# Value projection spread through the heads, GLA queries ahead of the gates' product, and a reordered layer norm

**Trace summary.** How to read it: one execution, slowest core, us unless ns; L and a number is a source line. 1 busy time by engine, 2 the same in 40 slices (tenths; PEclk the granted TensorE clock), 3 DMA queues, 4 the chain that set the end, 5 groups by cost and what they waited for, 6 DMA issues and landing times.

```text
span 1115.6 us, 20267 instructions
## 1 busy us (share of the span) xinstructions
PE 1056.9 (95%) x7901; PEld 980.8 (88%) x7901; DVE 722.0 (65%) x1127; ACT 554.9 (50%) x956; POOL 224.9 (20%) x248
## 2 busy tenths in 40 slices
PE   5999988999999899999999999989996999999998
PEld 5577677999999697889999999978874999999998
DVE  4785777776754657768565655666769765655654
ACT  2223555554453675527454544655447764544453
POOL 0110002233311021012333310141210223332102
PEclk9999989999999999999999999989999999999999
DMA  9972464567566353504555456644430265544651
GB/s 351 401 274 76 151 228 150 170 226 265 160 174 192 124 179 139 212 1 147 193 188 181 149 157 189 230 145 158 147 139 18 76 227 180 196 143 143 204 190 39
DMA packets 183556, 192.78 MB, mean 173 GB/s; under 512 B 5881, under 2 KB 143394, under 8 KB 183490
## 3 DMA queue, kind: packets, MB, share of 16 engines
q1 hardware_dynamic: 182480, 191.15, 50.8%
q0 software_dynamic: 144, 0.52, 0.2%
q10 hardware_dynamic: 866, 0.21, 0.1%
HBM read 190.83 MB, written 1.05 MB: 172 GB/s over the span
## 4 chain that ended last, share of the span: by engine, by line
PE 54%; DVE 5%; ACT 3%; issue 2%; POOL 1%; POOLq 0%; ACTq 0%
PE gemm L2047 17%; PE gemm L2049 17%; PE gemm L2048 16%; DVE wlo L1361 1%; PE aux L2522 1%; ACT whi L874 1%; DVE neg_max L2000 1%; PE aux L2578 1%; PE aux L2572 1%; DVE d_p L2016 1%; DVE state L1913 0%; DVE g_b L1867 0%; ACT ohi L1110 0%; ACT om L1112 0%; ACT d_p L1316 0%
## 5 line engine op out<-in xcount | busy, mean ns | idle before, releaser
L1361 DVE TENSOR_TENSOR wlo<-raw,whi 128x1024 fp32r<-128x1024 f32 (+2 forms) x324 | 369.2, 1184 | 77.9 <-ACT whi L874 77.4
L2047 PE MATMUL gemm<-ohi,whi 128*128 128x256 f32 x1376 | 388.8, 283 | 1.5 <-DVE wlo L1361 1.3
L2048 PE MATMUL gemm<-olo,whi 128*128 128x256 f32 x1376 | 385.8, 280 | 0.0
L2049 PE MATMUL gemm<-ohi,wlo 128*128 128x256 f32 x1376 | 384.3, 279 | 0.0
L874 ACT ACTIVATE whi<-raw 128x1024 fp32r<-128x1024 f32 (+2 forms) x324 | 288.7, 956 | 65.7 <-PE gemm L2049 51.0
L2047 PEld LDWEIGHTS gemm<-ohi,whi 128*128 128x128 f32 x1376 | 259.7, 189 | 4.9 <-issue 2.5
L2048 PEld LDWEIGHTS gemm<-olo,whi 128*128 128x128 f32 x1376 | 259.9, 189 | 0.6 <-issue 0.5
L2049 PEld LDWEIGHTS gemm<-ohi,wlo 128*128 128x128 f32 x1376 | 259.8, 189 | 0.0
L2049 PE MATMUL gemm<-acthi,wlo 128*128 128x256 f32 x528 | 147.8, 280 | 0.0
L2047 PE MATMUL gemm<-acthi,whi 128*128 128x256 f32 x528 | 147.5, 279 | 0.0
L2048 PE MATMUL gemm<-actlo,whi 128*128 128x256 f32 x528 | 147.3, 279 | 0.0
(11 more groups left out here) (364 smaller groups left out, 1515.7 us busy)
## 6 DMA issues: line engine op xcount, KB each, us to landing
raw<-in_ffn_w_in SPq DMA_DIRECT2D x44, 1024.0 KB, 6.1
raw<-in_ffn_w_out SPq DMA_DIRECT2D x32, 704.0 KB, 5.7
part<-in_w_ada SPq DMA_DIRECT2D x32, 512.0 KB, 10.6
raw<-in_gla_w_in SPq DMA_DIRECT2D x6, 2048.0 KB, 7.7
raw<-in_diff_w_in SPq DMA_DIRECT2D x6, 2048.0 KB, 7.7
raw<-in_w_gate SPq DMA_DIRECT2D x11, 1024.0 KB, 6.3
raw<-in_w_up SPq DMA_DIRECT2D x11, 1024.0 KB, 8.5
raw<-in_w_down SPq DMA_DIRECT2D x16, 704.0 KB, 5.4
```

The costliest lines, as they stand in the source:

```text
L1361: dve.tensor_tensor(wlo[hslot][:, q * w:(q + 1) * w], raw[slot][:, q * w:(q + 1) * w], whi[hslot][:, q * w:(q + 1) * w].bitcast(F32), ALU. ...
L2047: pe.matmul(dst, st_hi, mv_hi, start=start, stop=False)
L2048: pe.matmul(dst, st_hi, mv_lo, start=False, stop=False)
L2049: return pe.matmul(dst, st_lo, mv_hi, start=False, stop=stop_)
```

**Old kernel.**

| what | value |
|---|---|
| time, median of 3 runs | 1120.56 us (1120.24 to 1121.69) |
| time of the profiled execution | 1117.48 us |
| span of the profile | 1115.6 us |
| TensorE busy | 1056.9 us (95%) |
| VectorE busy | 722.0 us (65%) |
| ScalarE busy | 554.9 us (50%) |
| GpSimd busy | 224.9 us (20%) |
| mean granted TensorE clock | 0.987 |

**Task.**

```
x = layer_norm(a*x + g1*mixer(x)); x = layer_norm(a*x + g2*swiglu(x))      # block 1
for i in (0, 1):                                                           # block 2
    hn = rms_norm(h, norm_mix[i])
    mix = gla_mixer(hn) if i == 0 else diff_attn_mixer(hn)
    h = h + mix; h = h + swiglu_2(rms_norm(h)); h = h + sigmoid(rms_norm(h) @ wg) * (p[i] @ wp)

def gla_mixer(h):
    q, k, v, r, zf, zb = split(h @ w_in)        # 512, 512, 1024, 1024, 16, 16 columns
    la_f = log_sigmoid(zf @ w_gate_f + b_gate_f) / 16      # and la_b from zb
    ...                                         # chunks of 64, both directions

def diff_attn_mixer(h):
    q, k, v = split(h @ w_in)                   # 1024 columns each, 8 heads
    q, k = rope(rms_norm(q)), rope(rms_norm(k))
    for head in range(8):
        s = einsum('tqd,tkd->tqk', q, k) / 8    # t = 0, 1
        pr = softmax(s)
        o = (pr[0] - lam * pr[1]) @ v           # 256 x 128
    return (rms_norm(o) * 0.36) @ w_out
```

**Change tried.** Three parts. (1) The value projection of the differential stage is cut into 64 steps of three 256-column products, four quarters of 16 steps; quarter 0 runs ahead of the heads, the other 48 steps lie in the eight heads, six in each, ahead of that head's transposes. The splits of the second value slab and of the first output slab move into the heads as well, and the product with the values is put ahead of the value steps, on one bank. (2) In GLA the query projection runs first, k by k over its four tiles as operands come; the gates' product, the statistics and the gate products follow, two warming products go, and VectorE takes the sum of squares that GpSimd made. (3) In the layer norm ScalarE squares the mean straight from PSUM, VectorE centres tiles 0 and 1 singly, computes the first output tile itself and starts on the first low part sooner.

```diff
@@ tiles, order of the wide phases
-        d_v, d_o = sb("d_v", 2048, at=U + 4096), sb("d_o", 2048, at=U + 6144)
+        d_v, d_o = sb("d_v", 2048, at=U + 4096), sb("d_o", 2048, at=place["ohi"])
+        VALUE_BANKS = (G[3], X[3], X[1], X[3])
-        WIDE = ("gate_up0", "out1", "out2")
+        WIDE = ("gate_up0", "gla_q", "out1", "out2")
@@ ScalarE: layer norm
-                me.next(mean_ready)
-                me.did(act.activation(sq_sum[:, :], mean[:, :], ACT.Square), mean_squared)
+                me.next(mean_done)
+                me.seen(mean_done)
+                me.did(act.activation(sq_sum[:, :], X[0][:, 0:T], ACT.Square, scale=1.0 / D), mean_squared)
...
-                    me.did(act.activation(tl(om, t), tl(res, t), ACT.Identity, bias=b[:, t:t + 1], scale=g[:, t:t + 1]),
-                           om_ready)
+                    if t:
+                        me.did(act.activation(tl(om, t), tl(res, t), ACT.Identity, bias=b[:, t:t + 1],
+                                              scale=g[:, t:t + 1]), om_ready)
@@ ScalarE: GLA
-            gemm("gla_q")
+            for q in range(3):
+                ahead(PH["gla_q"], At(0), q)
             root(X[0], T + 2, 1.0 / D, 1, rstd[:, :])
+            ahead(PH["gla_q"], At(0), 3)
             gemm("gla_k")
@@ ScalarE: differential stage
-            gemm("diff_v", evac(v_dst(d_v), v_ready, v_scale))
+            VALUES, OUT2 = (PH["diff_v"], At(0)), (PH["diff_v"], At(1))
+
+            def take_values(j):
+
+                wait(act, tile_done, PH["diff_v"].tile0 + j + 1)
+                bank = VALUE_BANKS[j]
+                for tt in range(TT):
+                    ins = act.activation(d_v[:, tt * D + 256 * j:tt * D + 256 * (j + 1)], bank[:, tt * 256:(tt + 1) * 256],
+                                         ACT.Copy, scale=v_scale(tt))
+                me.did(ins, v_ready)
+
+            for q in range(4):
+                ahead(*VALUES, q)
+            take_values(0)
...
+                if i in (2, 5, 7):
+                    take_values({2: 1, 5: 2, 7: 3}[i])
+                if 3 <= i <= 6:
+                    ahead(*OUT2, i - 3)
@@ VectorE: layer norm
-                me.link(dve.tensor_scalar(rstd[:, 0:T], rstd[:, 0:T], 0.0, EPS1, ALU.max, ALU.add), var_ready)
-                center(0)
-                center(2)
+                me.did(dve.tensor_scalar(rstd[:, 0:T], rstd[:, 0:T], 0.0, EPS1, ALU.max, ALU.add), var_ready)
+                me.link(dve.tensor_scalar(mean[:, :], X[0][:, 0:T], 1.0 / D, None, ALU.mult), mean_ready)
+                center(0, 1)
+                center(1, 1)
                 me.next(sd_ready)
                 me.again(centered)
                 wait(dve, tile_done, PH["out0" if n == 0 else "down0"].tile0 + 8)
                 scale(0, 1)
+                me.again(normed)
+                me.link(dve.tensor_scalar(tl(om, 0), tl(res, 0), g[:, 0:1], b[:, 0:1], ALU.mult, ALU.add))
                 scale(1, 1)
+                rest_alone(0)
+                center(2)
+                me.again(centered)
                 scale(2, 2)
-                rest(0)
@@ VectorE: GLA
-            for q in range(4):
+            SQUARED = 4
+            for t in range(1, KT):
+                dve.wait_ge(sq_ready, SQUARED + t + 1)
+                me.link(dve.tensor_tensor(sq_sum[:, :], tl(sq, 0) if t == 1 else sq_sum[:, :], tl(sq, t), ALU.add),
+                        gla_summed if t == KT - 1 else None)
+            for q in range(3):
                 low(PH["gla_k"], At(0), q)
...
+            low(PH["gla_k"], At(0), 3)
@@ VectorE: differential stage
-            gemm("diff_v", None, lambda at, t: turn(6 + t) if at.i == 0 else None)
+            VALUES, OUT2 = (PH["diff_v"], At(1)), (PH["out2"], At(0))
+            low(*VALUES, 0)
+            low(*VALUES, 1)
+            turn(6)
+            turn(7)
...
+                if i in (0, 1):
+                    low(*VALUES, 2 + i)
+                if 3 <= i <= 6:
+                    low(*OUT2, i - 3)
@@ TensorE: GLA
+            gemm("gla_q", dve_read, olo_from=start)
             ph = PH["gla_z"]
...
-                pe.wait_ge(olo_ready, start + k + 1)
...
-            gemm("gla_q", dve_read, after=lambda at, t: stats(tok=True) if t == 2 else None)
-            keep_warm(X[2], 2)
+            stats(tok=True, summed=gla_summed)
@@ TensorE: differential stage
-            gemm("diff_v", v_ready, shape="token", operand=(dhi, xlo), after=lambda at, t: partners(6 + t) if at.i == 0 else None)
-            pe.wait_ge(qk_ready, 8)
-            pe.wait_ge(v_ready, 8)
+
+            def value_steps(first, last):
+
+                for n in range(first, last):
+                    j, tt, k = n // (TT * KT), n // KT % TT, n % KT
+                    ph = PH["diff_v"]
+                    if n % (2 * TT * KT) == 0:
+                        pe.wait_ge(lo_ready, 4 * (ph.j0 + j // 2 + 1))
+                    bank = VALUE_BANKS[j]
+                    if n % (TT * KT) == 0:
+                        banks.claim(bank, v_ready)
+                    hi, lo = (slab_view(ph, b[(ph.j0 + j // 2) % 2], "token")[:, k, 256 * (j % 2):256 * (j % 2 + 1)]
+                              for b in (whi, wlo))
+                    ins = three(bank[:, tt * 256:(tt + 1) * 256], *[tl(b, k)[:, tt * P:(tt + 1) * P] for b in (dhi, xlo)],
+                                hi, lo, k == 0, k == KT - 1)
+                    if n % (TT * KT) == TT * KT - 1:
+                        ins.then_inc(tile_done, 1)
+
+            value_steps(0, 8)
+            partners(6)
+            partners(7)
+            value_steps(8, 16)
+
             def scores(i):
 
+                pe.wait_ge(qk_ready, 5 + i // 2)
...
             for i in range(NH + 2):
                 if i + 1 < NH:
                     scores(i + 1)
+                if i >= 2:
+                    h = i - 2
+                    banks.claim(X[2], mixed_ready)
+                    me.next(pt_ready)
...
+                if i < NH:
+                    value_steps(16 + 6 * i, 22 + 6 * i)
+                if i in (6, 8):
+                    group_stats((i // 2 - 3,), ones[:, :], d_nsq, X[1:2])
                 if 1 <= i <= NH:
```

More of the change, by code:

```diff
@@ L409, in build @@
         sq_ready, stat_done, sd_ready = sem("sq_ready"), sem("stat_done"), sem("sd_ready")
-        squares_summed = sem("squares_summed")
+        squares_summed, gla_summed = sem("squares_summed"), sem("gla_summed")
         mean_done, mean_ready, mean_squared, centered, normed, res_ready = (
@@ L728, in skip_squares @@
                 me.seen(sq_ready, SQ_BEFORE[name])
[L730 to L738, removed]
             def add_square(m, a0, slots, parity, n=None):
@@ L808, in _ @@
             skip_squares("gla_z")
-            sum_squares()
+            me.seen(sq_ready, KT)
             pool.wait_ge(z_ready, 1)
@@ L1220, in _, with silu_half @@
             gemm("gla_r")
-            for d in range(2):
+            def silu_half(d):
                 act.wait_ge(r_ready, 4 * (d + 1))
                 me.did(act.activation(tl(g_r, 4 * d, 4), tl(g_r, 4 * d, 4), ACT.Silu), r_act)
-            log_exp()
+            silu_half(0)
             def gated_square(h):
@@ L1234, in _ @@
                 if h == 0:
+                    silu_half(1)
+                    log_exp()
                     wait(act, tile_done, PH["gla_r"].tile0 + 8)
@@ L1324, in _ @@
                     me.next(trans_done)
+                    if i == 1:
+                        act.wait_ge(qk_ready, 8)
                     if i >= 3:
@@ L1675, in layer_norm, with center @@
                 me.again(dve_read)
[L1676 to L1680, removed]
+                def center(t, k=2):
+                    me.did(dve.tensor_tensor(v3(tl(res, t, k), k), v3(tl(res, t, k), k), bc(mean[:, :], k),
                                              ALU.subtract), centered)
@@ L1690, in rest, with rest_alone @@
                     me.did(low_part(t, tl(om, t), ohi, olo), olo_ready)
-                me.next(mean_done)
+                def rest_alone(t):
+                    me.next(ohi_ready)
+                    me.did(low_part(t, tl(om, t), ohi, olo), olo_ready)
+                g, b = (fold[:, 0:8], fold[:, 8:16]) if n == 0 else (fold[:, 32:40], fold[:, 40:48])
+                me.next(mean_done, 2)
                 me.next(mean_squared)
                 me.link(dve.tensor_tensor(rstd[:, 0:T], X[1][:, 0:T], sq_sum[:, :], ALU.subtract))
-                me.link(dve.tensor_scalar(rstd[:, 0:T], rstd[:, 0:T], 0.0, EPS1, ALU.max, ALU.add), var_ready)
-                center(0)
-                center(2)
+                me.did(dve.tensor_scalar(rstd[:, 0:T], rstd[:, 0:T], 0.0, EPS1, ALU.max, ALU.add), var_ready)
+                me.link(dve.tensor_scalar(mean[:, :], X[0][:, 0:T], 1.0 / D, None, ALU.mult), mean_ready)
+                center(0, 1)
+                center(1, 1)
                 me.next(sd_ready)
@@ L2004, in _ @@
                            max_ready)
```

(28 more changed lines are left out.)

**Estimate beforehand.** The prediction took TensorE as alternating between limit and idling in the differential stage, full with the value projection, then partly idle in the heads. Gains of 7 + 4 + 0.9, about 12 us, gave 1108.5 us, range 1103 to 1114.

**Outcome.** The kernel now needs 1.1% more time.

The changed kernel takes 1132.8 us (median of 4 runs, 1129.1 to 1137.04) against 1120.7 us (1120.24 to 1121.69): the ratio is 1.0113, 95% interval 1.0076 to 1.015. It is about 12 us slower where 12 us less was forecast. The profiled execution took 1134.82 us, its span is 1132.9 us, and the mean granted clock is 0.977 instead of 0.987.

The account below looks back on a forecast made before the run.

Parts of the forecast that it names:

- 7 in the differential heads: Differential stage: heads start about 16.7 us earlier but last 9.4 us longer, gain about 7 us.
- 4 in GLA with the second layer norm: GLA: query projection first lets gate products start near 400.5 instead of 404.4; about 4 us, shorter second layer norm included.
- 0.9 in the first: First layer norm: one step less and half-width centring give 0.9 us.
- the sum for the heads: Differential heads: TensorE 39.3 us, VectorE some 36, plus filling, draining and waits, estimated 44 us instead of 34.6.
- a flat allowance for waits: Differential heads: filling, draining and waits between engines, included in the 44 us without a separate figure.
- The other terms: Differential heads: start about 16.7 us earlier, TensorE work 39.3 us, VectorE some 36 us.
- The rival: Head loop: three-engine ring pays value steps and splits in full, 1124 us with lowered GLA clock; slower given 0.03.
- The rival's 54 us: Differential heads: 8 heads x (3.5 + 2.1 + 1.2) us, eating all of the 16.7 us won.
- the other two parts: GLA with the second layer norm, about 4 us, and the first layer norm, 0.9 us.
- A chance of 3 in 100 for a slower kernel: Whole kernel: slower given 0.03, within 0.2% 0.03, faster by over 0.2% 0.94.
- 3.9 forecast: GLA: gate products start near 400.5 instead of 404.4.
- TensorE's idle time before them: GLA: TensorE idles before the gate products because the root comes late; no size given.

Follow-up runs that it names:

- the first three experiments: Changed kernel with four low parts one step later, 1113.39 us; with value product behind transposes, 1121.12 us; with differential stage taken back, 1117.13 us.
- the last: Changed kernel with three products of ones put before the product with the values in head steps 3 to 6: 1130.65 us, ratio 1.009.

**Why the prediction was wrong.**

Forecast were 1108.5 us (1103 to 1114) and a gain of 12 us: 7 in the differential heads, 4 in GLA with the second layer norm, 0.9 in the first. Measured were 1132.8 us, a loss of 12.

- **Main cause.** Four quarters of the next weight slab are split inside four heads, high part on ScalarE behind the copy of the transposes, low part on VectorE ahead of the next head's maxima and of the copy of a head's output. The changed order on TensorE has the product with the values, which needs that copy because its result has a single PSUM bank, ahead of the value steps and of the transposes. So the transposes of one head wait for the splits that wait for the transposes of the head before: about 11 us in each of four heads (43.1 us in all) instead of 4.7. With the four low parts alone moved one head step later, behind that step's maxima, copy and softmax difference, the kernel took 1113.4 us instead of 1132.8, and these four steps 19.9 us. The stage grew by 17.5 us in the trace (118.8 to 136.3 us); with that one move it shrank by 5.2 us.
- **The step that failed** is the sum for the heads: TensorE's work of 39.3 us, VectorE's of 36 and a flat allowance for waits gave 44 us, where the heads took 68.1. The other terms held: the heads began 16.9 us sooner (16.7 forecast), VectorE was busy for 36.7 us, and with the low parts moved TensorE was busy for 40.2 us and the heads took 45.5. What was wrong is that the allowance covered the waits. Busy sums of the engines bound a loop from below only. What sets its time is the longest way round through programs that each run in order, and with the splits that way is 8.3 us a head at full clock. ScalarE was not in the sum at all: four high parts of about 1 us and three evacuations of 0.8 us raised its work from 24.2 to 30.5 us, and the high parts lie on the way round in each of the four heads, an evacuation in one. It could have been walked through in the diff: transposes, copy, high part, low part, maxima and copy of the output, with durations of 0.4 to 1.3 us and about 5 us together in the trace of the kernel before, then the product with the values (1.0 us) and eighteen value products (2.1 us).
- **The rival** named in the prediction was a ring of 3.5 + 2.1 + 1.2 us in each of eight heads, and 1124 us. That a ring would close over the value steps and a split was right; its members and its size were not. Its 3.5 us are VectorE's old round of maxima, scaling, difference and copy. The measured ring leaves scaling and difference out, and has ScalarE's copy and high part and the product with the values in it. It closes only in the four heads that follow a split of this slab, but there it took 11 us, not 6.8. The rival's 54 us are 3 us more than 34.6 + 16.7, so that 1124 us supposed besides that the whole 4.9 us forecast for the other two parts were lost. A chance of 3 in 100 for a slower kernel was too small; the diff showed every link of the ring. With the product with the values put back behind the transposes, a ring of 7.1 us was left and the kernel took 1121.1 us. Whether two banks for that product, as in the kernel before, would open the ring was not run.
- **The clock made it worse.** In the ring TensorE stands idle 3.6 to 4.6 us in each head, and the granted clock fell from 1.00 to 0.69 and 0.84 over these stretches, partly at 1.2 instead of 2.4 GHz: the product with the values took 2.07 us instead of 1.06. The Trainium skill, "TensorE: Matmul & The Clock Gate", Part 1, describes a gate that passes half of the pulses until activity releases it; the trace agrees, as that product took twice as long behind the idle time. With three of the four waits filled by products of constants, those steps fell from 11.0, 10.7 and 11.5 us to 8.3, 8.3 and 9.9 us, at a clock of 1.00. Of the 23 us that the four steps lost against the kernel with the low parts moved, some 8 are thus the clock's (6.6 measured, and 1.6 for the fourth step, an estimate from its 9.9 us and the 8.3 us of a filled one) and 15 the ring's; with the low parts moved no clock was lost.
- **GLA** was sized rightly in its first part: with the query projection ahead of the gates' product, the gate products start 3.6 us sooner after the layer norm's first sum (24.8 instead of 28.4 us), for 3.9 forecast. TensorE's idle time before them, 2.2 us, had been foreseen; that the clock may fall behind it had no price in the sum. In two of five profiles with this order it did not fall, and GLA with the second layer norm gave 5.1 and 5.2 us; in three it did, and they gave 2.0 to 2.2. So the 4 us forecast lie between the two, which is in part luck: 1.5 us less waiting at the first GLA head (0.7 instead of 2.2 us), where one of ScalarE's two silus and a table load moved behind the copy of the first keys, had not been foreseen. With the layer norm and GLA parts alone the kernel took 1117.1 us, 3.4 us less than before.
- **The first layer norm** gave about what was forecast: from its last statistic to the first product of the next phase 5.05 us (186.69 to 191.74) instead of 5.82 us (181.97 to 187.79), 0.8 us for 0.9 forecast. The clock was lowered in both stretches (0.55 from 185 to 190 us in the changed kernel, 0.67 from 180 to 185 us before), so how much of the 0.8 us is the new order is not shown.
- **Without the ring** the differential stage gave 5.2 us, not 7: the heads took 45.5 instead of 44 us, and from their end to the first product of the second output slab it is 0.9 us more than before (14.3 instead of 13.4 us). TensorE then waits for ScalarE in the last heads, 4.1 us in four pieces, as ScalarE evacuates value quarters and splits a slab between its exponentials.

**What to carry to other kernels.**

When work of a later stage is slotted into a pipelined loop over several engines, write down each engine's order of one iteration and follow the waits until they come back to where they began; the longest such way sets the loop's period, however idle each engine is. The low parts stood at the end of VectorE's iteration, but that is also ahead of the next iteration's maxima, and there they waited for a high part that ScalarE had only just made. A split or copy that is needed much later belongs behind the work of the next iteration that another engine waits for: one instruction moved by one step, in four heads, was worth 19 us here. VectorE still waited up to 1.2 us for a high part at the new place, but TensorE didn't wait for VectorE in these heads. A wait of some microseconds on TensorE can also cost clock afterwards, so that a new wait may be dearer than its own length: behind waits of 3.6 to 4.6 us in the heads the clock fell, behind waits of 2.1 to 3.5 us in the heads of another order it did not, and behind the one of 2.2 us in GLA it fell in three profiles of five.

**What the runs showed of the hardware.**

The same code doesn't always take the same time: the kernel before took 1115.05 to 1126.59 us in the 25 runs made beside the first three experiments, 1119.35 to 1125.13 us in the seven beside the last, and 1120.24 to 1121.69 us in the first four. Four runs are too few to show such a spread. In the two profiles first compared, the stretch from 100 to 200 us, whose program the change doesn't touch up to the first layer norm, had a clock of 0.94 and 0.92 (two halves) before and 0.90 and 0.90 after, and by the second layer norm the changed kernel was 4.8 us late (380.69 against 375.92). The four other profiles with the changed first part reached the same place at 376.53, 377.21, 377.85 and 379.52 us. From there to the gate products all five took 24.8 us. So where the clock falls differs from run to run and moves later stages by some microseconds, and stages are better compared between two marks of their own than by their place in the span.
